# Three up pairs before the last two down-projections, and a new order of VectorE's work on the four plain tiles

### Which function is being tuned?

```python
u = rms_norm(x, P['g_pre_ff'][l])
h = jnp.square(jax.nn.relu(jnp.einsum('bsd,df->bsf', u, P['w_up'][l])))
x = x + rms_norm(jnp.einsum('bsf,fd->bsd', h, P['w_down'][l]), P['g_post_ff'][l])
```

### What was edited?

`FF_STEPS` now ends with up 11, up 12, up 13, down 6, down 7. The last pair's two hidden tiles get a place of their own (`H_LAST`), over the sums of tokens that its own products read; they are rounded and split during down 6 as other pairs are, and the tile-by-tile handling of that pair goes. Down 7 is computed tile by tile without the split by input halves. At the plain tiles VectorE's list goes from relu 0, 1, 2, square 0, 1, 2, low 0, 1, 2, relu 3, square 3, low 3 to relu 0, 1, 2, square 0, 1, low 0, square 2, low 1, relu 3, low 2, square 3, low 3, and down 0 asks for its second PSUM slot only when its first block has used the first hidden tile.

```diff
--- before.py
+++ after.py
 FF_STEPS = [("down", 0), ("up", 0)]
-for _d in range(1, DOWNS):
-    FF_STEPS += [("up", 2 * _d - 1)] + ([("up", 2 * _d)] if 2 * _d < PAIRS else []) + [("down", _d)]
+for _d in range(1, DOWNS - 1):
+    FF_STEPS += [("up", 2 * _d - 1), ("up", 2 * _d), ("down", _d)]
+FF_STEPS[-1:] = [("up", PAIRS - 1), ("down", DOWNS - 2), ("down", DOWNS - 1)]
...
-SPLITS = FF_PLAIN + PAIRS + 1
+SPLITS = FF_PLAIN + PAIRS
...
+        H_LAST = region(S0, 2, NT), region(S0 + 2 * NT, 2, NT)
...
+
+        def hidden(p):
+
+            if p == PAIRS - 1:
+                return H_LAST[0], H_LAST[1], 0
+            return H_HL[0], H_HL[1], hidden_tile(p)
+
+        def step_ahead(step):
+            return FF_STEPS[FF_STEPS.index(step) - 1]
...
                 def down(d):
 
                     if d == 0:
-                        parts = [(e, 1, e + 1) for e in range(FF_PLAIN)]
+                        parts = [(H_HL[0], H_HL[1], e, 1, e + 1) for e in range(FF_PLAIN)]
                     else:
-                        parts = [(hidden_tile(p), 2, FF_PLAIN + p + 1) for p in (2 * d - 2, 2 * d - 1)]
-                    if d == DOWNS - 1:
-                        t = hidden_tile(PAIRS - 1)
-                        parts[1:] = [(t + 1, 1, SPLITS - 1), (t, 1, SPLITS)]
-
-                    def job(k0, tile, count, c, ps):
-                        first = k0
-                        if d == DOWNS - 1 and k0 >= 2:
-                            k0 = 5 - k0
+                        parts = [(*hidden(p), 2, FF_PLAIN + p + 1) for p in (2 * d - 2, 2 * d - 1)]
+
+                    def job(k0, h_hi, h_lo, tile, count, c, ps):
                         for k in range(count):
-                            for w, x in ((w_hi, H_HL[0]), (w_hi, H_HL[1]), (w_lo, H_HL[0])):
+                            for w, x in ((w_hi, h_hi), (w_hi, h_lo), (w_lo, h_hi)):
                                 for po, nn, so in HALVES:
                                     mm = pe.matmul(ps[:, po:po + nn], w[:, c + (k0 + k) * P:c + (k0 + k + 1) * P],
                                                    x[:, tile + k, so:so + nn],
-                                                   start=(first + k == 0 and w is w_hi and x is H_HL[0]),
-                                                   stop=(first + k == 3 and w is w_lo))
-                        if first + count == 4:
+                                                   start=(k0 + k == 0 and w is w_hi and x is h_hi),
+                                                   stop=(k0 + k == 3 and w is w_lo))
+                        if k0 + count == 4:
                             mm.then_inc(job_done, 1)
 
                     b0 = FF_FIRST["down", d]
                     if d:
                         wait_combined(l * PAIRS + max(p for kind, p in FF_STEPS[:FF_STEPS.index(("down", d))]
                                                       if kind == "up"), "b22")
-                    early = range(2) if d in (0, DOWNS - 1) else range(0)
-                    blocks = [(block(b0 + e), slot()) for e in early]
+                    early, blocks = 2 if d == 0 else 0, []
                     k0 = 0
-                    for tile, count, splits in parts:
+                    for *h, count, splits in parts:
                         pe.wait_ge(h_split, l * SPLITS + splits)
-                        for c, ps in blocks:
-                            job(k0, tile, count, c, ps)
+                        for e in range(early):
+                            if k0 == 0:
+                                blocks.append((block(b0 + e), slot()))
+                            job(k0, *h, count, *blocks[e])
                         k0 += count
-                    for e in range(len(early), KT):
+                    for e in range(early, KT):
                         c, ps = block(b0 + e), slot()
                         k0 = 0
-                        for tile, count, _ in parts:
-                            job(k0, tile, count, c, ps)
+                        for *h, count, _ in parts:
+                            job(k0, *h, count, c, ps)
                             k0 += count
 
...
                 def round_pair(p):
-                    t = hidden_tile(p)
-                    round_hidden(FF_PLAIN + p, H_HL[0][:, t:t + 2], TMP)
+                    h_hi, _, t = hidden(p)
+                    round_hidden(FF_PLAIN + p, h_hi[:, t:t + 2], TMP)
 
...
-                    if p and ("up", p - 1) == FF_STEPS[FF_STEPS.index(("up", p)) - 1]:
+                    if p and ("up", p - 1) == step_ahead(("up", p)):
                         round_pair(p - 1)
                     product_used(0)
                     for i in range(1, len(PRODUCTS)):
                         product_used(i)
-                        if p == PAIRS - 1 and i == 5:
-                            round_hidden(FF_PLAIN + p, H_HL[0][:, hidden_tile(p) + 1], TMP[:, 1])
 
                 def down(d):
-                    if d == DOWNS - 1:
-                        round_hidden(SPLITS - 1, H_HL[0][:, hidden_tile(PAIRS - 1)], TMP[:, 0])
                     for e in range(KT):
                         act.wait_ge(job_done, l * JOBS + n["job"] + 2)
                         n["job"] += 1
                         block_used(FF_FIRST["down", d] + e)
-                        if 0 < d < DOWNS - 1 and e == 0:
-                            round_pair(2 * d)
+                        kind, p = step_ahead(("down", d))
+                        if d and kind == "up" and e == 0:
+                            round_pair(p)
...
-                def low_hidden(i, t, count, src):
+                def low_hidden(i, h_hi, h_lo, src):
                     dve.wait_ge(h_rounded, l * SPLITS + i + 1)
-                    v.tensor_tensor(H_HL[1][:, t:t + count], src, H_HL[0][:, t:t + count].bitcast(F32),
-                                    ALU.subtract).then_inc(h_split, 1)
+                    v.tensor_tensor(h_lo, src, h_hi.bitcast(F32), ALU.subtract).then_inc(h_split, 1)
+
+                def low_tile(e):
+                    low_hidden(e, H_HL[0][:, e], H_HL[1][:, e], half(e))
+
+                def low_pair(p):
+                    h_hi, h_lo, t = hidden(p)
+                    low_hidden(FF_PLAIN + p, h_hi[:, t:t + 2], h_lo[:, t:t + 2], TMP)
 
                 for e in range(3):
                     relu(e)
-                for e in range(3):
-                    square_half(e)
-                low_hidden(0, 0, 1, TMP[:, 0:1])
-                low_hidden(1, 1, 1, TMP[:, 1:2])
-                low_hidden(2, 2, 1, SQ[:, 0:1])
+                square_half(0)
+                square_half(1)
+                low_tile(0)
+                square_half(2)
+                low_tile(1)
                 dve.drain()
                 relu(3)
+                low_tile(2)
                 square_half(3)
-                low_hidden(3, 3, 1, TMP[:, 1:2])
+                low_tile(3)
 
...
-                    if p == PAIRS - 1:
-                        dve.drain()
-                        v.tensor_tensor(TMP[:, 1], TMP[:, 1], TMP[:, 1], ALU.mult).then_inc(h_squared, 1)
...
-                    t = hidden_tile(p)
-                    if p == PAIRS - 1:
-                        v.tensor_tensor(TMP[:, 0], TMP[:, 0], TMP[:, 0], ALU.mult).then_inc(h_squared, 1)
-                        low_hidden(FF_PLAIN + p, t + 1, 1, TMP[:, 1:2])
-                        low_hidden(FF_PLAIN + p + 1, t, 1, TMP[:, 0:1])
-                    else:
-                        v.tensor_tensor(TMP, TMP, TMP, ALU.mult).then_inc(h_squared, 1)
-                        if not before_down:
-                            low_hidden(FF_PLAIN + p, t, 2, TMP)
+                    v.tensor_tensor(TMP, TMP, TMP, ALU.mult).then_inc(h_squared, 1)
+                    if not before_down:
+                        low_pair(p)
 
                 def down(d):
-                    following = [p for kind, p in FF_STEPS[FF_STEPS.index(("down", d)) + 1:][:1]]
+                    following = [p for kind, p in FF_STEPS[FF_STEPS.index(("down", d)) + 1:][:1] if kind == "up"]
+                    kind, pair = step_ahead(("down", d))
...
-                        if e == 1 and 0 < d < DOWNS - 1:
-                            low_hidden(FF_PLAIN + 2 * d, hidden_tile(2 * d), 2, TMP)
+                        if e == 1 and d and kind == "up":
+                            low_pair(pair)
```

### What does the profiler show before the change?

One profiled execution on the slowest core, in us unless ns is written; L12 is line 12 of the kernel. 1 busy time (PEld: TensorE's weight loads), 2 busy tenths in 40 slices (PEclk: granted clock), 3 DMA queues, 4 the chain that ended last, 5 costly groups with the idle time before them and its releaser, 6 DMA issues.

```text
span 2666.0 us, 42889 instructions
## 1 busy us (share of the span) xinstructions
PE 2474.4 (93%) x17468; PEld 2350.5 (88%) x17468; DVE 1623.5 (61%) x2511; ACT 917.7 (34%) x1702; POOL 1010.4 (38%) x532
## 2 busy tenths in 40 slices
PE   7899999999998899999898999999999888999996
PEld 7779889988987799999787898899999878899996
DVE  5771465465574787667677615644555647876766
ACT  4442112244334343333244421123443343433331
POOL 3113223212333158677321132232223322676761
PEclk9999989999999999999999999999999999999998
DMA  3103212222222223222221121132222222232322
GB/s 139 46 29 98 62 44 90 76 78 95 81 68 92 76 87 102 81 88 96 83 71 42 46 93 49 49 97 69 89 93 80 67 84 88 83 96 81 102 81 79
DMA packets 67266, 209.96 MB, mean 79 GB/s; under 512 B 8113, under 2 KB 16177, under 8 KB 67073
## 3 DMA queue, kind: packets, MB, share of 16 engines
q10 hardware_dynamic: 46656, 169.89, 19.8%
q1 hardware_dynamic: 20416, 37.34, 4.0%
HBM read 191.45 MB, written 15.75 MB: 78 GB/s over the span
## 4 chain that ended last, share of the span: by engine, by line
PE 78%; DVE 13%; DVEq 4%; ACT 2%; DMA 2%; issue 2%; SPq 0%; ACTq 0%
PE job L466 37%; PE job L844 14%; PE job L792 6%; PE aside L529 4%; PE scores L509 3%; PE job L480 3%; PE scores L792 3%; PE scores L393 2%; DVE rstd L1397 2%; PE aside L519 1%; DMA raw<-in_w 1%; PE aside L792 1%; DVE rstd L1405 1%; PE job L490 1%; DVE q L1408 1%
## 5 line engine op out<-in xcount | busy, mean ns | idle before, releaser
L466 PE MATMUL job<-arena,w_hi 128*128 128x288 f32 (+1 forms) x5600 | 1036.2, 306 | 15.5 <-DVE q L1664 5.3
L884 POOL TENSOR_TENSOR w_lo<-raw,w_hi 128x1024 fp32r<-128x1024 f32 x204 | 503.6, 2469 | 1388.5 <-ACT w_hi L911 1388.5
L466 PEld LDWEIGHTS job<-arena,w_hi 128*128 128x128 f32 x5600 | 836.0, 191 | 53.0 <-issue 24.7
L466 PE MATMUL job<-arena,w_lo 128*128 128x288 f32 (+1 forms) x2800 | 610.7, 296 | 0.0
L466 PEld LDWEIGHTS job<-arena,w_lo 128*128 128x128 f32 x2800 | 457.3, 190 | 0.0
L844 PE MATMUL job<-arena,w_hi 128*128 128x288 f32 x2048 | 363.0, 300 | 17.8 <-DVE tmp L1862 7.9
L911 ACT ACTIVATE w_hi<-raw 128x1024 fp32r<-128x1024 f32 x204 | 214.9, 1054 | 444.1 <-PE job L466 249.6
L844 PEld LDWEIGHTS job<-arena,w_hi 128*128 128x128 f32 x2048 | 305.4, 192 | 23.8 <-issue 17.1
L844 PE MATMUL job<-arena,w_lo 128*128 128x288 f32 x1024 | 221.4, 298 | 0.0
L890 POOL TENSOR_TENSOR w_lo<-w_sums,w_hi 128x512 fp32r<-128x512 f32 x112 | 182.5, 1638 | 85.3 <-ACT w_hi L925 84.4
L890 POOL TENSOR_TENSOR w_lo<-prob,w_hi 128x512 fp32r<-128x512 f32 x106 | 161.1, 1532 | 81.4 <-ACT w_hi L925 81.4
(11 more groups left out here) (226 smaller groups left out, 3846.4 us busy)
## 6 DMA issues: line engine op xcount, KB each, us to landing
raw<-in_w ACTq DMA_DIRECT2D x264, 512.0 KB, 3.5
prob<-in_w ACTq DMA_DIRECT2D x60, 512.0 KB, 3.5
x_spill<-x SPq DMA_DIRECT2D x8, 576.0 KB, 2.8
x<-x_spill SPq DMA_DIRECT2D x8, 576.0 KB, 5.9
bias<-in_bias SPq DMA_DIRECT2D x16, 256.0 KB, 2.7
x<-in_x SPq DMA_DIRECT2D x4, 576.0 KB, 8.8
cs<-in_rope SPq DMA_DIRECT2D x4, 576.0 KB, 3.4
out_o_bandk<-k SPq DMA_DIRECT2D x8, 288.0 KB, 3.2
```

What stands on the lines that cost most here:

```text
L466: mm = pe.matmul(ps[0:m, po:po + nn], w[:, c:c + m], x[:, k, so:so + nn], start=(k == 0 and w is w_hi and x is hl[0]), stop=(k == kt - 1 a ...
L884: nc.gpsimd.tensor_tensor(w_lo[:, c:c + D], RAWS[u % RAW], w_hi[:, c:c + D].bitcast(F32), ALU.subtract).then_inc(lo_done, 1)
```

### What were the times without the change?

| | before |
|---|---|
| time, median of 3 | 2662.28 us |
| the profiled execution: its own time, its span | 2667.75 us, 2666.0 us |
| TensorE (PE) busy | 2474.4 us, 93% |
| VectorE (DVE) busy | 1623.5 us, 61% |
| ScalarE (ACT) busy | 917.7 us, 34% |
| GpSimd (POOL) busy | 1010.4 us, 38% |
| chain of waits: TensorE, VectorE | 78%, 13% of the span |

### What did the forecast say?

TensorE was taken to bound the feed-forward, with only its idle stretches and the slow matmuls behind them to win. Sum: 2 x (4.2 + 3.5 - 0.7) = 14 us, so 2648 us, range 2640 to 2656 us.

### Did it help?

New time over old: 0.9945, so faster.

The kernel took 2647.57 us (median of five runs, 2643.99 to 2653.05) against 2662.28 us: 14.7 us less. The ratio is 0.9945, with a 95% interval from 0.9928 to 0.9962, that is 10 to 19 us.

What follows compares the result with a forecast made beforehand.

Steps and rivals of the forecast that it cites:

- The plain tiles: Start of down 0: TensorE's 4.0 us wait for relu 3 and slow matmuls behind it shrink, 3.5 us a layer.
- The last pair: Start of down 7: the wait for the pair's low part and slow matmuls behind it go, about 4.2 us a layer.
- The run of three pairs: Up 11 to up 13: pair 13's weight sums make VectorE fall behind, a cost of 0.7 us a layer.
- The way to the slower side: Each layer: VectorE's late weight sums stop TensorE for a whole pair, 11.2 us, giving 2670 us; chance of slower 0.03.

### Why was the prediction right, and which of its terms were not?

The forecast was 2648 us, and 2647.57 us came out. That the two agree to within 0.5 us is luck: the interval of the gain goes from 10 to 19 us, and one cost was taken more than three times too small, while two gains were taken too small as well. The mechanism is not luck. The main cause is as forecast: TensorE bounds the feed-forward, and the change removes two waits of TensorE in each layer together with the half-speed matmuls behind them, without touching the number of matmuls. Ahead of down 0 the wait for relu 3 went from 4.0 to 1.2 us, and the granted clock behind it from 0.50 to 1.00; ahead of down 7 the wait of 2.6 us for the last pair's low part went altogether, with the 1.6 us that the 18 matmuls behind it took too long. With the move of the pair alone the kernel was 3 to 9 us faster, with the work on the plain tiles alone 6 to 12 us, and the two ratios, 0.9979 and 0.9967, multiply to 0.9946, where the whole measured 0.9945.

- **The plain tiles, forecast 3.5 us a layer.** Right in mechanism and a little small: from the 48 matmuls ahead of VectorE's relu of the third plain tile to the first product of the first pair the time fell by 4.6 and 4.0 us. The idle time left was forecast as 1.4 us and was 1.2 us, and the clock stayed at 1.00 behind it, where it had been 0.50 behind 4.0 us. The new order alone does not keep the clock up: with it, but both PSUM slots asked for at once, TensorE stood 2.1 and 2.2 us, the clock fell to 0.50 in both layers, and this part took 1.2 to 1.7 us longer. That is less than the 0.8 us of the six matmuls and the 1.7 us of lost speed together, because TensorE's later waits in the same down-projection, above all for VectorE's copies, fell from 1.1 and 1.3 us to 0.4 and 0.3 us. The later slot without the new order was not tried. The Trainium skill, "TensorE: Matmul & The Clock Gate", section "Part 1: The HAM clock gate", says that the throttled state is the default and that activity releases it; the trace agrees, with 0.50 behind the long wait of the kernel before and 1.00 again once its matmuls ran on.

- **The last pair, forecast 4.2 us a layer before any cost.** Nearly right: without the last pair's weight sums, which leaves the move with next to no cost, the stretch from up 11 to the first reciprocal behind down 7 was 4.7 and 4.8 us shorter than before.

- **The run of three pairs, charged with 0.7 us a layer.** This term was mis-sized: it is 2.4 us. Leaving out VectorE's four weight sums of the last pair shortened the same stretch by 2.41 us in both layers. The forecast took the one present run of three pairs, with its one wait of 1.1 us, and reduced it because VectorE starts up 11 less far behind. But that wait is not all that VectorE's delay costs there: 0.2 and 0.7 us of waiting follow in the down-projection behind it in layer 1 of the kernel before, 0.3 and 0.4 us in layer 2, and the forecast left them out. The new run has the same three waits: 1.0 us at t1, one of the seven block products of up 13, 0.2 to 0.3 us at the first output tile of down 6 and 0.5 us at the third, 1.8 us together. The remaining 0.6 us are not told apart by the trace; the first matmuls behind a wait take longer than usual, which can be a part of it. VectorE's lead at up 11 does not help, because at up 12 it waits 1.23 us for ScalarE's rounding of the pair before: in layer 2 its low part ends at 2549.87 us, the four sums follow until 2553.56 us, and only then does the combining begin that TensorE waits for until 2556.54 us. Without the sums that combining began 3.7 us earlier, counted from product t2 of up 11, and TensorE did not wait.

- **The sum.** The parts that the change touches became 13.3 us shorter in both layers together, where 14 us were forecast: the plain tiles brought 8.6 instead of 7.0 us, the move of the pair 9.5 instead of 8.4 us, and the run of three pairs took 4.8 instead of 1.4 us. The errors nearly cancel. The medians say 14.7 us with an interval of 10 to 19 us, which holds both.

- **The other 11 us between the two profiles.** The profiled executions differ by 23.8 us, of which 11.0 us lie in layer 2 ahead of its feed-forward (896.8 us before, 885.8 us after), where the program does not differ. Most of it is TensorE's own busy time for the same matmuls, 832.2 against 825.1 us, and the mean granted clock goes with it: 0.97 before (896.8 us), with the plain tiles alone (891.0 us) and without the last sums (894.9 us), 0.98 after (885.8 us), with the pair's move alone (886.0 us) and with both slots asked for at once (887.4 us). These are single executions. The profiled execution of before, 2667.75 us, was above all five of its timed runs and that of after, 2643.99 us, the fastest of its five. The early return of x is not ruled out as a part of it, but the timed runs leave it little room: the pair's move alone gave 3 to 9 us, of which 4.7 us lie in its own stretch. Why the clock differs between executions was not settled.

- **The way to the slower side** (late weight sums that stop TensorE for a whole pair) did not come: VectorE's delay at the new run costs 2.4 us a layer, not 11.2 us.

### What carries over to other kernels?

A wait of the bounding engine is worth its own length and that of the slow matmuls behind it: here 4.0 us of idle cost 1.6 us more in layer 2 and 2.6 us in layer 1 (42 matmuls in 7.23 and 8.16 us instead of 5.6). But the next wait takes some of it back, so the whole part up to the next common mark is to be read, not the wait alone, and it should be cut close: the plain tiles with down 0 agreed within 0.4 us in three kernels alike there, where the long stretch around them scattered by 2.3 us. When a step moves between two others, ask what chain the side engine now runs there: VectorE's 3.7 us of weight sums cost TensorE 2.4 us between two pairs, and no wait of TensorE for them shows where they stood before, beside a down-projection. A difference between two single profiles should be cut into the stretches that the change touches and the rest: here 11 us of 23.8 us lay where the program had not been changed.

### What had not been expected of the hardware

Behind idle times of the same length the granted clock can be different. In the kernel with the plain tiles alone TensorE stood 2.6 us ahead of down 7 in both layers; in layer 1 the clock stayed at 1.00 and 18 matmuls took 2.66 us, in layer 2 it was 0.50 and they took 4.16 us. The Trainium skill, "TensorE: Matmul & The Clock Gate", section "Part 1: The HAM clock gate", says that the number of slow matmuls varies between runs of one kernel; here it varies between two layers of one run. And the fall can come late: with both slots asked for at once, behind 2.1 and 2.2 us of idle, the clock averaged 0.80 in the first 1.9 to 2.0 us of matmuls and was 0.50 in the 2.0 us after them, in both layers.
